# Projection, mixer and compression of a decoder layer under one block, with w1 in 4 KB rows and the engines' orders redone

**Profiler page.** One profiled execution on the slowest core, in us unless ns is written; L12 is line 12 of the kernel. 1 busy time (PEld: TensorE's weight loads), 2 busy tenths in 40 slices (PEclk: granted clock), 3 DMA queues, 4 the chain that ended last, 5 costly groups with the idle time before them and its releaser, 6 DMA issues. The chain is left out here.

```text
span 1841.2 us, 38750 instructions
## 1 busy us (share of the span) xinstructions
PE 1699.6 (92%) x16137; PEld 1491.2 (81%) x16137; DVE 1101.3 (60%) x1943; ACT 569.2 (31%) x1218; POOL 372.5 (20%) x477
## 2 busy tenths in 40 slices
PE   4998899998999989999998988686999999999997
PEld 1998889887999988999984455454887999998776
DVE  3213667877666437889975554563786544443556
ACT  1334433433222223433426755233634100000000
POOL 0000820000001324222115770443000000000600
PEclk8998999988999999999998999899999999999999
DMA  7446776363546877666557560786772233234231
GB/s 270 138 129 179 191 238 193 113 182 111 163 152 202 270 270 270 199 202 201 159 141 299 197 181 9 257 279 223 213 219 72 84 89 92 82 91 141 81 112 63
DMA packets 241283, 311.11 MB, mean 169 GB/s; under 512 B 41557, under 2 KB 192493, under 8 KB 235222
## 3 DMA queue, kind: packets, MB, share of 16 engines
q1 hardware_dynamic: 211862, 176.72, 31.4%
q0 software_dynamic: 29248, 131.93, 22.1%
HBM read 281.19 MB, written 79.61 MB: 196 GB/s over the span
## 5 line engine op out<-in xcount | busy, mean ns | idle before, releaser
L307 PE MATMUL inp_acc<-hh,inp_wh 128*128 128x272 f32 (+1 forms) x1072 | 338.8, 316 | 17.8 <-DVE inp_wl L279 14.8
L307 PE MATMUL inp_acc<-hh,inp_wl 128*128 128x272 f32 (+1 forms) x1072 | 314.9, 294 | 0.0
L307 PE MATMUL inp_acc<-hl,inp_wh 128*128 128x272 f32 (+1 forms) x1072 | 314.8, 294 | 0.0
L307 PEld LDWEIGHTS inp_acc<-hh,inp_wh 128*128 128x128 f32 (+1 forms) x1072 | 205.9, 192 | 32.9 <-DVE inp_wl L279 15.3
L307 PEld LDWEIGHTS inp_acc<-hl,inp_wh 128*128 128x128 f32 (+1 forms) x1072 | 207.0, 193 | 3.4 <-issue 3.1
L307 PEld LDWEIGHTS inp_acc<-hh,inp_wl 128*128 128x128 f32 (+1 forms) x1072 | 206.1, 192 | 0.4
L274 DVE CAST trk_wh<-trk_w 128x1024 fp32r<-128x1024 f32 x62 | 46.6, 751 | 179.2 <-PE trk_pz L288 123.9
L279 DVE TENSOR_TENSOR inp_wl<-inp_w,inp_wh 128x1024 fp32r<-128x1024 f32 x64 | 77.4, 1209 | 121.0 <-ACT inp_wh L461 119.9
L1444 PE MATMUL cmp_pH<-cmp_RTh,cmp_w1h 128*128 128x256 f32 (+3 forms) x512 | 149.7, 292 | 0.0
L1444 PE MATMUL cmp_pH<-cmp_RTl,cmp_w1h 128*128 128x256 f32 (+3 forms) x512 | 146.5, 286 | 0.0
L1444 PE MATMUL cmp_pH<-cmp_RTh,cmp_w1l 128*128 128x256 f32 (+3 forms) x512 | 146.3, 286 | 0.0
(11 more groups left out here) (602 smaller groups left out, 3732.8 us busy)
## 6 DMA issues: line engine op xcount, KB each, us to landing
trk_w<-in_w_ffn_dram SPq DMA_DIRECT2D x66, 512.0 KB, 4.0
out_dram<-in_cache_dil_dram POOLq DMA_DIRECT2D x64, 511.0 KB, 5.8
inp_w<-in_w_in_dram SPq DMA_DIRECT2D x63, 512.0 KB, 6.9
sdi_kv<-in_cache_dil_dram SPq DMA_DIRECT2D x288, 64.0 KB
ringA<-in_w_ada_dram SPq DMA_DIRECT2D x16, 1024.0 KB, 7.7
PT<-inp_o SPq DMA_DIRECT2D x58, 272.0 KB, 4.6
ada_wada<-in_w_ada_dram SPq DMA_DIRECT2D x8, 1024.0 KB, 14.3
out_dram<-in_cache_dil_dram POOLq DMA_DIRECT2D x16, 508.0 KB, 7.9
```

The costliest lines, as they stand in the source:

```text
L307: i = pe.matmul(out, l, r, start=(first and n == 0), stop=(last and n == 2))
```

**Old kernel.**

- median of three runs: 1832.04 us (1827.5 to 1838.42)
- the profiled execution's own time: 1842.96 us
- its span: 1841.2 us
- TensorE busy: 1699.6 us, 92%
- VectorE busy: 1101.3 us, 60%
- ScalarE busy: 569.2 us, 31%
- GpSimd busy: 372.5 us, 20%
- mean granted clock of TensorE: 0.966

**Computes.**

```python
h = x * (1.0 + sc_m) + sh_m
q_a, kvc, kvs, kvw, g_a, p_b, q_c, k_c, v_c, g_mrg = _split(h @ lp['w_in'], IN_SPLITS)
...
kvc_full = jnp.concatenate([paged_rows(past['nsa_cmp'], past['page_table']), kvc], axis=3)
...
kc = compress_rows(kvc_full[:, 0], lp['phi_w1'][0], lp['phi_pe'][0], lp['phi_w2'][0])
vc = compress_rows(kvc_full[:, 1], lp['phi_w1'][1], lp['phi_pe'][1], lp['phi_w2'][1])
...
o_b, new['rwkv'], new['rwkv_shift'] = rwkv7_mix(p_b, shift0, S0, lp)

def compress_rows(rows, w1, pe, w2):
    hid = lax.conv_general_dilated(rows.reshape(B * G, L, dk), w1, (CMP_STRIDE,), 'VALID', ...)
    hid = jax.nn.gelu(hid + jnp.einsum('ld,ldh->h', pe, w1))
    return (hid @ w2).reshape(B, G, -1, dk)

# the recurrence of mixer B, one token
sa = jnp.einsum('bhij,bhj->bhi', S, -kk_t)
S = S * d_t[:, :, None, :] + sa[..., None] * b_t[:, :, None, :] + v_t[..., None] * k_t[:, :, None, :]
```

**Modification.** Projection, mixer, compression and the samples' dilated attention run in one block, without the barrier between them; buffers that they share are guarded by waits on semaphores (`retired`, `rows_stored`, `normed`, `kept`, `evac`) instead. `later` puts the compression's and the dilated programs behind the projection in each engine's order, and some of their first pieces into its tail (`tail`). PSUM and SBUF are laid out so that both can be alive, and `proj.finish` is cut into parts that wait for less.

Each partition of w1 now takes 8 rows of the weight that lie together in memory, one run of 4 KB instead of eight of 512 bytes. To match it, the transposes of the cached rows, and of pe, read with a step of 8 elements.

`moves.at` adds to a place in an engine's order a shift from the table `MOVED`, which has shifts for the projection, the mixer, the samples' recurrence, the compression and the dilated attention. The samples' recurrence, the copies of results and the norm come at other places by it; what they compute is the same.

```diff
+class Moves:
+
+    def __init__(self):
+        self.seen = {}
+
+    def at(self, name, position):
+
+        n = self.seen.get(name, 0)
+        self.seen[name] = n + 1
+        return position + MOVED[name].get(n, 0)
+
+
+moves = Moves()
+
+
+
+MOVED = {
+    "projection.scalar 2": {26: 0.25, 27: 0.25},
...
+    "mixer.prepare_tensor 3": {1: -1.2, 2: -0.1, 3: 0.25, 4: -0.5},
+    "mixer.prepare_tensor 4": {1: -0.7, 2: -0.1, 4: -0.5},
+    "mixer.prepare_tensor 5": {0: -0.8, 1: -0.8, 2: -1.3, 3: -1.3, 4: -1.2, 5: -1.2},
...
+    "compression.tensor 1": {0: 3.2},
+    "compression.tensor 2": {0: 3.2},
+    "compression.tensor 3": {0: 3.2, 12: 0.1, 13: 0.1, 14: 0.1, 18: 0.25, 19: 0.25, 20: 0.25, 29: -0.25, 30: -0.35, 31: -0.35},
...
+    def rows_stored(self, eng, last):
+
         for s in range(3):
-            sp.wait_ge(self.stored[s], 16 * len([n for n in self.stored_tiles if n % 3 == s]))
+            eng.wait_ge(self.stored[s], 16 * len([n for n in self.stored_tiles if n % 3 == s and n <= last]))
...
         sp.dma_start(self.reset[:, :], a["c_reset"]).then_inc(self.consts, 16)
         pt = a["PT"][TILE0["pb"] * P:TILE0["pb"] * P + SHIFT_W, :].rearrange("(n p) t -> p n t", p=P)
         for e in range(5):
-            yield (-0.1, 5)[e] if e < 2 else self.e_at(e, -3)
+            yield moves.at("mixer.sync 2", (-0.1, 5)[e] if e < 2 else self.e_at(e, -3))
             if e == 0:
                 for s in range(3):
...
         yield -15
         sp.dma_start(m["pages"][:, :], a["page_lanes"]).then_inc(m["pages_in"], 16)
         sp.dma_start(m["lane"][:, :], a["c_lane"]).then_inc(m["pages_in"], 16)
-        yield start_of(5) + 18
+        yield start_of(5) + 14
         self.retired(sp)
-        w1 = a["phi_w1"][0].rearrange("v l d h -> v (l d) h").rearrange("v (c p) h -> p v c h", p=P)
-        sp.dma_start(m["first_w1"][:, :, :], w1[:, 0]).then_inc(m["w1_in"], 16)
-        sp.dma_start(m["first_pe"][:, :], a["phi_pe"][0].rearrange("v l d -> (v l d)").rearrange("(c p) -> c p", p=P)).then_inc(m["w1_in"], 16)
+        sp.wait_ge(self.sample.back, 16)
+        w1 = a["phi_w1"][0].rearrange("v l d h -> v (l d) h").rearrange("v (n p c) h -> p v n c h", n=2, c=8)
+        sp.dma_start(m["first_w1"][:, :, :].rearrange("p (n c) h -> p n c h", n=2), w1[:, 0]).then_inc(m["w1_in"], 16)
+        sp.dma_start(m["first_pe"][:, :], a["phi_pe"][0].rearrange("v l d -> (v l d)").rearrange("(n x) -> n x", n=4)).then_inc(m["w1_in"], 16)
 
     def early_vector(self, dve):
...
 
     def early_pool(self, pool):
-        yield start_of(5) + 19
+        yield moves.at("mixer.early_pool 1", start_of(5) + 16.5)
         self.retired(pool)
         pool.wait_ge(self.m["pages_ready"], 4)
...
             dve.wait_ge(self.gated, i + 1)
-            dve.tensor_tensor(o, o, d, ALU.mult).then_inc(self.free, 1)
+            if e in (0, 4):
+                c(dve.tensor_tensor(o, o, d, ALU.mult))
+                dve.sem_inc(self.free, 1)
+                dve.sem_inc(self.normed, 1)
+            else:
+                dve.tensor_tensor(o, o, d, ALU.mult).then_inc(self.free, 1)
 
 
...
+END = start_of(5) + 34
+
+
+def tail(x):
+
+    return start_of(5) + x - END
+
+
+def later(program):
+
+    for x in program:
+        yield x + END
 
...
...
         self.R = lambda w: first[:, (w % 6 + 2) % 4] if w % 6 < 4 else second[:, w % 6 - 4]
         self.Rp = m["oaT"][:, :, :].rearrange("p k t -> p (k t)")[:, 0:2048].rearrange("p (i n) -> p i n", i=2)
         self.RTh, self.RTl = sb("RTh", [P, 2, 8, self.NX + 1], F32R), sb("RTl", [P, 2, 8, self.NX + 1], F32R)
+        self.w1h, self.w1l = (sb("w1h0", [P, 16, P], F32R), second_h), (sb("w1l0", [P, 16, P], F32R), second_l)
+        self.pH = ps("pH", [P, 2, 512])
+        even = ps("pK0", [P, 512])
         self.pT = ps("pT", [P, 4, 512])
-        self.pH = ps("pH", [P, 2, 512])
-        self.pK = ps("pK", [P, 2, 512])
+        self.pK = (even, ps("pK1", [P, 512]))
         (self.wfree, self.loaded, self.idx, self.ix, self.pet, self.pek, self.hck, self.turned, self.high,
...
+    def early_sync(self, sp):
+        a = self.a
+        yield moves.at("compression.early_sync 1", tail(15))
+        self.mix.retired(sp)
+        self.proj.turned_stored(sp)
+        sp.dma_start(self.w2[:, :, :], a["phi_w2"][0].rearrange("v h d -> h v d")).then_inc(self.loaded, 16)
+
     def sync(self, sp):
         a = self.a
-        w1 = a["phi_w1"][0].rearrange("v l d h -> v (l d) h").rearrange("v (c p) h -> p v c h", p=P)
-        sp.dma_start(self.w1, w1[:, 1]).then_inc(self.w1in, 16)
-        sp.dma_start(self.w2[:, :, :], a["phi_w2"][0].rearrange("v h d -> h v d")).then_inc(self.loaded, 16)
+        w1 = a["phi_w1"][0].rearrange("v l d h -> v (l d) h").rearrange("v (n p c) h -> p v n c h", n=2, c=8)
+        sp.dma_start(self.w1.rearrange("p (n c) h -> p n c h", n=2), w1[:, 1]).then_inc(self.w1in, 16)
 
...
         for w, (s, c) in enumerate(self.work):
             if w < 3:
                 continue
-            if w >= self.NR:
+            if w == 3:
+                pool.wait_ge(self.mix.normed, 2)
+            elif w == 4:
+                yield 0
+                pool.wait_ge(self.proj.done, 2 * len(self.proj.tiles))
+            elif w >= self.NR:
                 pool.wait_ge(self.turned, self.read(w - self.NR))
-            gather_pages(pool, a, self.m["idx"], self.R(w), self.got[w % self.NR], s, c)
+            gather_pages(pool, a, self.m["pageidx"], self.R(w), self.got[w % self.NR], s, c)
...
                         pe.wait_ge(self.kept, k - 3)
                     for j in range(4):
                         kc = kq * 4 + j
-                        i = pe.transpose(pT[:, k % 4, j * P:j * P + r], x[:, kc * P:(kc + 1) * P], m["ident"][0:r, 0:r])
+                        i = pe.transpose(pT[:, k % 4, j * P:j * P + r], x[:, kc:8 * P:8], m["ident"][0:r, 0:r])
                     i.then_inc(self.turned, 1)
                     k += 1
...
+        yield moves.at("compression.tensor 1", tail(21.2))
+        pe.wait_ge(self.mix.lvk, 4 * (NL - 1))
+        self.mix.retired(pe)
         turn(0, (0, 1))
-        yield -0.5
+        yield moves.at("compression.tensor 2", tail(22.2))
         pe.wait_ge(m["w1_in"], 32)
-        pe.transpose(pK[:, 0, 256:288], m["first_pe"][:, :], m["ident"][0:32, 0:32]).then_inc(self.pet, 1)
+        pe.wait_ge(self.proj.kept, self.proj.turn_mark(len(self.proj.tiles)))
+        for c in range(8):
+            i = pe.transpose(pK[0][:, 256 + c:288:8], m["first_pe"][:, c:8 * P:8], m["ident"][0:4, 0:4])
+        i.then_inc(self.pet, 1)
         for w in range(len(self.work)):
-            yield w
...
...
         def high(w):
             if w >= 2:
                 act.wait_ge(self.hd, w - 1)
+            else:
+                act.wait_ge(self.mix.normed, w + 1)
             for k, at, x in self.keep_at(w):
                 act.wait_ge(self.turned, k + 1)
...
-                    i = dve.tensor_copy(dst, pK[0:n, w % 2, h * HD:(h + 1) * HD])
+                    i = dve.tensor_copy(dst, pK[w % 2][0:n, h * HD:(h + 1) * HD])
                 i.then_inc(self.ok, 1)
 
-        yield -2.9
+        yield moves.at("compression.vector 2", tail(18.2))
...
+def mix_and_compress(nc, a, m, proj, mix, cmp, dil):
+
+
+    with nc.Block() as block:
+
+        @block.sync
+        def _(sp):
+            weave(proj.sync(sp), mix.sync(sp), mix.early_sync(sp), later(cmp.early_sync(sp)), later(dil.early_sync(sp)))
+            proj.rows_stored(sp, len(proj.tiles))
+            cmp.sync(sp)
+            dil.sync(sp)
+
+        @block.gpsimd
+        def _(pool):
+            weave(mix.pool(pool), shift_caches(pool, proj, a, m["copied"]), mix.early_pool(pool), later(cmp.pool(pool)))
+
+        @block.tensor
+        def _(pe):
+            weave(proj.tensor(pe), mix.prepare_tensor(pe), mix.chunk_tensor(pe), mix.state_tensor(pe), mix.norm_tensor(pe),
+                  later(cmp.tensor(pe)), later(dil.tensor(pe)))
+
+        @block.scalar
+        def _(act):
+            weave(proj.scalar(act), mix.prepare_scalar(act), mix.chunk_scalar(act), mix.state_scalar(act), mix.norm_scalar(act),
+                  later(cmp.scalar(act)), later(dil.scalar(act)))
+
...
+            stage = ExitStack()
             with ExitStack() as first:
                 for name in ("hh", "hl"):
                     m[name] = first.enter_context(nc.sbuf_tensor(name, [P, KD, NT], F32R))
-                for phase in FIRST:
-                    phase(nc, a, m)
+                conditioning(nc, a, m)
+                proj = Projection(nc, a, m, stage, first)
+                mix = Mixer(nc, a, m, stage, first, proj)
+                mix.sample = SampleRecurrence(nc, a, m, mix.ot, sem_maker(nc, stage, "rws"), sb_maker(nc, first, "rws"))
             for name, chunks in (("oaT", 4), ("ocT", 2)):
                 m[name] = mixer.enter_context(nc.sbuf_tensor(name, [P, chunks, NT], F32))
             with ExitStack() as nsa:
...
```

(94 more changed lines are left out.)

220 lines of the change are left out of this document (95 added, 125 removed), and 106 rows, old and new, of the table MOVED.

**Forecast.** The prediction took TensorE to bound the kernel where the change acts. It counted 8 us for the barrier and 8 us for the mixer's order, 1832 - 16 = 1816 us, 8 times in 10 between 1790 and 1845 us.

**After the run.** The edit saved 0.87% of the run time.

The changed kernel takes 1818.96 us (median of six runs, 1811.7 to 1825.96), the kernel before 1834.28 us (six runs, 1827.5 to 1838.42). The ratio is 0.9913, with a 95% interval of 0.9891 to 0.9936: faster by 0.9%, some 15 us. The profiled executions, with spans of 1817.2 us after and 1841.2 us before, lie further apart, 24.0 us; the profiled execution before is 8.7 us above its median (1842.96 against 1834.28 us). So times come from the medians and ratios here, and the traces tell places.

What follows compares the result with a forecast made beforehand.

Steps and rivals of the forecast that it cites:

- the first term: Between projection and compression: removing the barrier frees about 10.5 us of idle and lost clock, counted as 8 us.
- the second: In the mixer's stage: the new order takes part of 15.5 us of lost clock and idle, counted as 8 us.
- The step that failed: Where projection meets compression: of about 10.5 us, some moves into the projection's tail, so 8 us were counted as gain.
- The term of the mixer's order: In the mixer's stage: the new order can take part of 15.5 us; 8 us counted, an estimate.
- three stretches of 10 us: In the mixer's stage: clocks of 0.58, 0.71 and 0.56, that is 11.5 us, beside 2.0 + 2.0 us of idle.
- The rival: Compression's transposes: 512 weight loads with a step of eight elements cost 36 us, giving 1852 us; chance 15%.

**Why the total came out as forecast and its terms did not.**

The forecast was 1816 us, from two terms of 8 us: one for the barrier between projection and compression, one for the new order of the mixer. The measured time is 1818.96 us, 15.3 us below the kernel before where 16 us were forecast. The sum held by luck: the first term brought nothing measurable, the second was about half of what was measured, and a third was left out. Added to the kernel before one after the other, the parts of the change gave +11.2 us for the missing barrier with the 4 KB rows (1834.34 to 1845.58 us), -18.8 us for the mixer's order (to 1826.81 us) and -7.9 us for the compression's order (to 1818.96 us).

**The main cause is the new order of work, not the missing barrier.** The kernel before with the new orders and with its barrier kept took 1817.66 us, ratio 0.9893 (0.9872 to 0.9914); the full change has 0.9913 (0.9891 to 0.9936). The two are not distinguishable: the missing barrier and the 4 KB rows of w1 bring nothing measurable beside the orders. With the barrier kept, the orders alone end the projection at 665.9 us of the trace instead of 682.4 us, and the compression takes 260.5 us from its first to its last product instead of 270.9 us. Without either order, the missing barrier made the kernel slower than before: 1845.58 us, ratio 1.0049 (1.0028 to 1.0069).

**The step that failed: "I count 8 us" for the barrier.** The gap between the last projection product and the first compression product did fall from 14.8 to 3.9 us. But the first transposes of the compression, which stood in the gap, now stand ahead of the last projection product, and a wait has come there. By the forecast's own measure, idle time and lost clock in the 20 us where the phases meet, about 10.5 us were lost before and 4.1 + 0.17 x 20 = 7.5 us after the change: 3.0 us went at that place, not 8 us. The forecast took 2.5 us off for the work that moves into the projection's tail, and left out what the early loads do to other loads. The change issues the load of w1 and the first six page gathers earlier, ahead of or beside the projection's last weights. The queue of SyncE and the gathers on GpSimd, in the kernel after:

```profile
635.94 2.86 SPq L1255 DMA_DIRECT2D first_w<-in_phi_w_dram  x1
...
642.28 3.70 SPq L511 DMA_DIRECT2D PT<-inp_o  x1
643.09 1.01 POOL L736 DMA_INDIRECT first_pages<-in_cache_nsa_cmp_dram,pageidx  x1 [0.33 <-issue]
...
646.03 5.00 SPq L502 DMA_DIRECT2D inp_w<-in_w_in_dram  x1
...
662.92 1.06 ACT L597 ACTIVATE inp_wh<-inp_w 128x1024 fp32r<-128x1024 f32 x1 [8.36 <-DMA inp_w<-in_w_in_dram]
```

The store ahead of the last weights takes 3.70 us to issue (0.33 us before the change), so they go out late; they are issued at 646.03 us and cast at 662.92 us, 16.9 us later. In the kernel before they are issued at 657.99 us, ahead of the load of w1 at 658.64 and of the gathers from 664.59 us on:

```profile
657.61 0.33 SPq L378 DMA_DIRECT2D PT<-inp_o  x1
657.99 0.44 SPq L369 DMA_DIRECT2D inp_w<-in_w_in_dram  x1
658.64 1.39 SPq L1118 DMA_DIRECT2D first_w<-in_phi_w_dram  x1
```

There they landed 9.2 us after their issue, and no engine waited for them. After the change TensorE waits 4.1 us for the last weights, and its granted clock falls to 0.50, half of full speed, from 665 to 670 us:

```profile
665.00:670.00 5.00, 4.71 (x21) 4.72 (x22) 4.58 (x14) 0.00 (x0) 1.51 (x1) 0.50 0.15 56
670.00:675.00 5.00, 5.00 (x41) 5.00 (x41) 3.91 (x5) 2.07 (x4) 2.36 (x2) 0.94 0.60 179
```

The last projection product starts 9.3 us later than with the same orders and the barrier kept (675.2 against 665.9 us), and the gap behind it is 10.7 us shorter (3.9 against 14.6 us): the compression begins only 1.4 us earlier. With the load of w1 and the gathers moved behind the last weights, and no other edit, the weights landed in 7.1 us, the wait went, the clock stayed at 1.00 and the compression began 8.4 us earlier than in the change. Even then little is left for the missing barrier: the compression begins 9.8 us earlier than with the barrier kept (670.7 against 680.5 us) and ends 2.7 us earlier (938.3 against 941.0 us), and the times, 1815.36 and 1817.66 us, are not distinguishable. Of the 7.1 us lost inside the compression, TensorE waits 2.6 us for VectorE, another 2.6 us are the estimate for the transposes' step (below), and the rest is open. The Trainium skill (DMA: Bandwidth & Descriptors, Queues, rings and completion order) says that each DMA engine takes turns between the queue rows it has work for; by that, a weight load shares the engines with gathers that are issued beside it. The trace agrees as far as it shows this: the DMA share is 1.01 to 1.04 from 645 to 660 us, while this load is on its way. A slow load alone is no wait, though: in the kernel before one that was issued at 645.33 us, at a share of 1.07 to 1.09, landed after 13.2 us, and TensorE did not wait for it.

**The term of the mixer's order was about half of what was measured.** It was put at 8 us. With the shifts of the projection, the mixer and the samples' recurrence taken out of the change, the kernel took 14.7 us more (1833.64 against 1818.96 us), though TensorE's wait for the last weights grew with it, from 4.1 to 6.8 us; taken out where the compression's order was out too, 18.8 us more (1845.58 against 1826.81 us). The forecast took what three stretches of 10 us showed, and half of that. The whole stage in one window, before and after, shows more:

```profile
140.00:660.00 520.00, 498.19 (x6152) 459.27 (x6151) 337.33 (x510) 182.03 (x336) 104.07 (x192) 0.96 0.61 186
```

```profile
140.00:660.00 520.00, 503.04 (x6276) 465.05 (x6275) 340.38 (x515) 185.43 (x342) 110.83 (x199) 0.98 0.65 198
```

TensorE starts 124 more products by 660 us; at 165 in 20 us, the pace in the compression, that is an estimate of 15 us. It is busy 4.9 us longer, and the mean clock rises from 0.96 to 0.98, about 0.02 x 520 = 10 us by these rounded means. The waits of TensorE from 200 us to the stage's end, before and after, show which went: those for VectorE at the start of a chunk (`rw_D <- obT`, and `rw_B` and `rw_D` behind VectorE's queue) are gone or small, and one of 5.3 us for a copy of ScalarE has come.

```profile
PE rw_B L939 <- DVE rw_TT L1001: 4.9, 2, 2.8
PE rw_B L919 <- DVEq L984: 3.9, 3, 2.0
PE rw_D L744 <- DVE obT L1209: 2.5, 1, 2.5
PE inp_acc L307 <- ACT inp_o L507: 2.0, 2, 1.7
PE rw_D L761 <- DVEq L897: 1.6, 2, 1.1
```

```profile
PE inp_tb L559 <- ACT inp_tok L605: 5.3, 1, 5.3
PE rw_B L1075 <- DVE rw_TT L1137: 4.3, 3, 3.4
PE rw_D L880 <- DVE obT L1351: 0.6, 1, 0.6
```

**A term was left out: the compression's own order.** With it taken out of the change, the kernel took 1826.81 us, 7.9 us more; the compression took 275.6 us instead of 264.4 us, and TensorE waited 4.8 us at once for low halves that VectorE makes behind the dilated attention. In that run TensorE is idle for 6.2 us of the compression and its mean clock is 0.98; in the change it has no idle time there and a clock of 1.00. In the kernel before these waits were 5.9 us in total, in five parts, and the forecast put nothing for them:

```profile
PE cmp_pT L1429 <- DVE cmp_RTl L279: 5.9, 5, 2.4
```

This gain of 7.9 us filled the place of the 8 us that were counted for the barrier.

**The rival did not come.** It was that loads of weights with a step of 8 elements would cost 36 us. They do take longer, 193 ns instead of 142 ns, but with the step and the long rows undone the time was the same within the noise (1820.44 us, ratio 0.9907). Sixteen transposes take 2.05 us with the step and 1.97 us without: 5 of the 51 ns more of a load come through to the pace, an estimate of 2.6 us for all 512 loads. The Trainium skill (TensorE: Matmul & The Clock Gate, the table at the page's head) says that TensorE's queue can pull weight loads ahead of products in flight; the trace agrees, since only 5 of 51 ns reach the pace. Where the Trainium skill (SBUF — State Buffer, Door 1: The DMA port swizzle) speaks of a penalty for each access that crosses to a new line of 16 bytes, the trace agrees that the load with the step is slower, by 51 ns for 128 columns; that the line is the reason is not shown.

What stays open: with neither of the new orders the missing barrier makes the kernel 0.5% slower, some 9 us. Its trace shows a wait of 7.8 us for the last weights, which the kernel before does not have, and 5.1 instead of 3.6 us at the next barrier. The waits for low halves are 5.9 us in both, but 5.7 us of them now come at once. A single profiled execution can lie 8.7 us from its median, so the sum can't be closed from these.

**What to carry to other kernels.**

A gap at a barrier is worth what the path behind it has left once the gap is gone: look at which loads it made wait, for they start earlier too and meet those that the end of the stage still needs; issue the last weights of a stage ahead of the next stage's prefetches (here the next stage then began 8.4 us earlier; a gain of the whole kernel was not shown). Short waits on an engine at the limit cost more than their length where the clock falls after them (here 4.1 us of waiting, then 0.50 x 5 = 2.5 us of clock), so count the products started in the whole stage, before and after, rather than a few waits. And when a change has several parts, run each alone with the others kept: a stage that got shorter in the trace of the whole change may owe it to another part.

**What the runs showed of the hardware.**

- A load of 128x128 fp32 weights took 193 ns with a step of 8 elements (32 bytes) in its rows and 142 ns without; sixteen transposes behind such loads took 2.05 us against 1.97 us.
- A load of 512 KB of weights landed 16.9 us after its issue began, with the load of w1 issued 10 us ahead of it and six gathers from 3 us ahead of it to 4 us behind; with these issued behind it, it landed in 7.1 us. The median of all such loads in the first of these profiles was 6.8 us.
- After a wait of 4.1 us TensorE's granted clock was 0.50 from 665 to 670 us (1.2 of 2.4 GHz) and 0.94 in the 5 us behind it.
